# Second attention of a two-block transformer kernel: the second head's copy between the exponentials, two weight halves in two parts

**Profile.** How to read it: one execution, slowest core, us unless ns; L and a number is a source line. 1 busy time by engine, 2 the same in 40 slices (tenths; PEclk the granted TensorE clock), 3 DMA queues, 4 the chain that set the end, 5 groups by cost and what they waited for, 6 DMA issues and landing times.

```text
span 842.7 us, 13688 instructions
## 1 busy us (share of the span) xinstructions
PE 830.7 (99%) x5091; PEld 723.9 (86%) x5091; DVE 650.7 (77%) x914; ACT 485.6 (58%) x714; POOL 110.6 (13%) x128
## 2 busy tenths in 40 slices
PE   8999999999999999999999999999999999999997
PEld 8998989989888888889888888989776988888895
DVE  7786667777866555789788888789876788888885
ACT  5646775435444444466666656567676676566543
POOL 3222120000500000010212100001222011210100
PEclk9999999999999999999999999999999999999999
DMA  8962234556565556526555555534332545555521
GB/s 324 324 238 101 100 133 154 220 196 227 175 228 196 192 183 233 191 99 232 194 194 200 193 190 178 193 150 151 107 144 101 178 172 200 203 196 199 192 108 50
DMA packets 24997, 152.47 MB, mean 181 GB/s; under 512 B 2460, under 2 KB 3956, under 8 KB 9204
## 3 DMA queue, kind: packets, MB, share of 16 engines
q1 hardware_dynamic: 23440, 145.31, 48.3%
q10 hardware_dynamic: 1507, 6.50, 2.0%
HBM read 150.71 MB, written 1.09 MB: 180 GB/s over the span
## 4 chain that ended last, share of the span: by engine, by line
PE 72%; DVE 2%; issue 2%; ACT 1%; POOL 0%; DVEq 0%; POOLq 0%; ACTq 0%
PE ups L1217 19%; PE ups L1220 10%; PE downs L1150 7%; PE downs L1151 7%; PE downs L1152 7%; PE ups L1264 3%; PE ups L1146 2%; PE ups L1145 2%; PE ups L1144 2%; PE ups L1185 1%; PE ups L1818 1%; PE ups L1759 1%; PE ups L1156 1%; PE downs L1303 1%; PE downs L1305 1%
## 5 line engine op out<-in xcount | busy, mean ns | idle before, releaser
L1957 DVE TENSOR_TENSOR w_lo<-w,w_hi 128x2048 fp32r<-128x2048 f32 x133 | 314.9, 2371 | 60.9 <-ACT w_hi L736 58.5
L736 ACT ACTIVATE w_hi<-w 128x2048 fp32r<-128x2048 f32 x133 | 254.3, 1914 | 84.6 <-PE downs L1152 35.7
L1217 PE MATMUL ups<-x_both,w_hi 128*128 128x512 f32 x704 | 220.8, 395 | 0.0
L1220 PEld LDWEIGHTS ups<-x_both,w_lo 128*128 128x128 f32 x704 | 132.2, 188 | 31.0
L1220 PE MATMUL ups<-x_both,w_lo 128*128 128x256 f32 x704 | 138.3, 278 | 0.0
L1144 PE MATMUL ups<-x_both,w_hi 128*128 128x256 f32 x400 | 115.0, 287 | 0.0
L1145 PE MATMUL ups<-x_both,w_hi 128*128 128x256 f32 x400 | 113.1, 283 | 0.0
L1146 PE MATMUL ups<-x_both,w_lo 128*128 128x256 f32 x400 | 113.1, 283 | 0.0
L1217 PEld LDWEIGHTS ups<-x_both,w_hi 128*128 128x128 f32 x704 | 109.1, 189 | 2.0
L1150 PE MATMUL downs<-w_hi,mid 128*128 128x512 f32 x272 | 106.1, 390 | 0.0
L1151 PE MATMUL downs<-w_hi,mid 128*128 128x512 f32 x272 | 106.0, 390 | 0.0
(11 more groups left out here) (258 smaller groups left out, 1155.6 us busy)
## 6 DMA issues: line engine op xcount, KB each, us to landing
w<-w_stream SPq DMA_DIRECT2D x134, 1024.0 KB, 4.8
gates<-vec_store ACTq DMA_DIRECT2D x5, 1024.0 KB, 6.0
region<-rpb SPq DMA_DIRECT2D x2, 768.0 KB, 12.2
gates<-x_in SPq DMA_DIRECT2D x2, 512.0 KB, 4.1
con<-consts SPq DMA_DIRECT2D x1, 801.0 KB, 7.9
result<-res SPq DMA_DIRECT2D x3, 256.0 KB, 2.0
proj<-bands ACTq DMA_DIRECT2D x1, 544.0 KB, 3.9
gates<-vec_store ACTq DMA_DIRECT2D x1, 512.0 KB, 5.8
```

Source lines behind the costliest of these rows:

```text
L736: a.activation(hi_of(n), w32[s][:, :], ACT.Copy).then_inc(w_hi_ready, 1)
L1217: m(bank, w_hi[s][:, w], x_both[fill % 2][:, k, :, :], start=(k == 0), stop=False, skip_group_check=True)
L1220: ins = m(bank[:, T:2 * T], w_lo[s][:, w], x_hi[fill % 2][:, k, :], start=False, stop=(k == DC - 1), skip_group_check=True)
L1957: v.tensor_tensor(lo_of(n), w32[s][:, :], hi_of(n).bitcast(F32), ALU.subtract).then_inc(w_lo_ready, 1)
```

**Starting point.**

| | before |
|---|---|
| median of 3 runs | 845.1 us (844.67 to 845.28) |
| the profiled execution: own time | 844.49 us |
| the profiled execution: span of the trace | 842.7 us |
| TensorE busy (span) | 830.7 us, 99% |
| VectorE, ScalarE, GpSimd busy | 650.7, 485.6, 110.6 us |
| second attention in the span | about 594 to 648 us |

**Task.**

```python
def swa_sink_attention(q, kk, vv, sinks):
    ...
    s = jnp.einsum('bnqhgd,bnkhd->bnhgqk', qb, kk)
    ...
    s = jnp.where(valid[None, :, None, None], s, NEG_INF)
    m = jnp.maximum(jnp.max(s, axis=-1, keepdims=True), sink)
    p = jnp.exp(s - m)
    denom = jnp.sum(p, axis=-1) + jnp.exp(sink - m)[..., 0]
    o = jnp.einsum('bnhgqk,bnkhd->bnhgqd', p, vv) / denom[..., None]
    ...

            m = swa_sink_attention(q, kk, vv, sinks[j]) @ w_o[j]
        x = x + rms_norm(m, mix_post_g[layer])
```

**Change tried.** Two edits. In ScalarE's loop the copy of head 2p + 1 moves from behind the sink terms to a place between the exponentials of the next pair's two heads. On VectorE the lower halves of rounds 3 and 5 are each made in two instructions of 1024 columns; the totals of the next pair stand between them, and the semaphore `w_lo_ready` is counted up by the second. The wait for `w_hi_ready` stands before each part. Rounds 1 and 2 keep the order of before.

```diff
@@ ScalarE
                 probs_out(16 + 2 * p, P + T)
                 if p + 1 < 8:
                     exps2(2 * p + 2)
+                probs_out(16 + 2 * p + 1, P + T)
+                if p + 1 < 8:
                     exps2(2 * p + 3)
                     sinks2(p + 1)
-                probs_out(16 + 2 * p + 1, P + T)
                 if p == 0:
                     turned_copy(2, 6)
@@ VectorE
+            def split_columns(at, n, first, last):
+
+                dve.wait_ge(w_hi_ready, at.unit(n + 1))
+                return v.tensor_tensor(lo_of(n)[:, first:last], w32[n % RING][:, first:last],
+                                       hi_of(n)[:, first:last].bitcast(F32), ALU.subtract)
+
             def split(at, n):
 
-                s = n % RING
-                dve.wait_ge(w_hi_ready, at.unit(n + 1))
-                v.tensor_tensor(lo_of(n), w32[s][:, :], hi_of(n).bitcast(F32), ALU.subtract).then_inc(w_lo_ready, 1)
+                split_columns(at, n, 0, UNIT).then_inc(w_lo_ready, 1)
@@ VectorE, the loop over the pairs
-            DVE_SPLITS = {1: U_Q + 1, 2: U_Q + 2, 3: U_Q + 3, 5: U_WO}
+            DVE_SPLITS = {1: U_Q + 1, 2: U_Q + 2}
+            DVE_SPLITS_HALVED = {3: U_Q + 3, 5: U_WO}
...
-                if p in DVE_SPLITS:
-                    next_split(STRAIGHT, DVE_SPLITS[p])
-                if p + 1 < 8:
+                if p in DVE_SPLITS_HALVED:
+                    n = DVE_SPLITS_HALVED[p] + RING
+                    split_columns(STRAIGHT, n, 0, UNIT // 2)
                     totals(p + 1)
+                    split_columns(STRAIGHT, n, UNIT // 2, UNIT).then_inc(w_lo_ready, 1)
+                else:
+                    if p in DVE_SPLITS:
+                        next_split(STRAIGHT, DVE_SPLITS[p])
+                    if p + 1 < 8:
+                        totals(p + 1)
```

**Outcome.** About level: a run takes 0.17% more time than it did.

The changed kernel took 846.57 us (median of 18 runs) against 844.96 us for the kernel before on the same chip (18 runs): 1.6 us slower, ratio 1.0017 with a 95% interval of 1.0011 to 1.0024. The forecast was 846.5.

The account below looks back on a forecast made before the run. TensorE bounds the kernel, with 1.6 us of second-attention waits to win. Pair 7's transposes 1.40 us late turn profiled 844.5 into 845.9; the profile lies 0.6 under the runs' median, giving 846.5 us, range 844.2 to 847.9.

Parts of the forecast that it names:

- The bound: TensorE, busy for all but 12 us; only its second-attention waits for copies and GpSimd, 1.6 us, can be won.
- The chain: Pairs 0 to 7 followed through ScalarE, VectorE, GpSimd and TensorE: pair 4's transposes 0.49 late, pair 7's 1.40.
- the sum: Forecast's addition of delays up to pair 7: transposes 1.40 late, GpSimd's start to transposes 1.87 in pairs 4 and 6.
- The bound from above: Pairs 4 and 6: no overlap of subtraction and GpSimd's spans, 1.22 us extra each, adding 2 x 0.23 in all.
- the extra: Added time from GpSimd's start to the transposes in pairs 4 and 6: 0.99 us, between 0 and 1.22.
- the marks named to look for: Signs: normalise 2.7 us or more in pairs 4 and 6, span and second parts 1.4 to 1.6, copy wait gone.
- closed up to pair 3: VectorE's queue runs without idle time from its late first rotation, so pair 3's exponentials are at 619.24, not 619.05.
- Round 0's delay: Pair 0: ScalarE stands 0.44 us, sink terms come 0.83 later, VectorE's next rotation starts about 0.2 late.
- the range for turns: Main case, VectorE and GpSimd alternating instruction by instruction: 846.5 us, own range 845.5 to 847.3, chance 0.56.
- No collision: Rival: GpSimd has read its small spans before VectorE's second part starts; no change, 845.1 us, chance 0.18.
- GpSimd keeping the ports: Rival: GpSimd holds them through four spans, second parts wait 1.62 us; 2.5 us slower, 847.6, chance 0.14.
- All waits gone: Rival: TensorE's waits for the copies and GpSimd's probabilities vanish; 1.6 us off, 843.5, chance 0.12.

Follow-up runs that it names:

- the run with the gap: The change plus a fill of 192 unused columns on VectorE before the second part; 847.17 us against 845.31 for the kernel before.
- e5: Only the copy moved, in rounds 1 to 3 alone, weight halves whole as in the kernel before; 845.33 us against that kernel's 845.31.

**Why the prediction was right.**

**The bound.** That only TensorE's waits were in play held: busy time is the same to 0.3 us, and all of the loss is in the stretch followed. That the forecast of 846.5 met 846.57 so closely is partly luck: the loss was 1.61 where 1.40 was forecast, and the kernel before took 844.96 beside it, not 845.1.

**The chain.** Set from pair 0's first transposes on (forecast less 598.14, measured less 598.63):

| step | forecast | measured |
|---|---|---|
| round 0: moved copy starts | 2.23 | 2.25 |
| GpSimd starts pair 4 | 23.95 | 23.97 |
| pair 4's transposes | 25.82 | 25.92 |
| pair 5's | 31.06 | 31.17 |
| GpSimd starts pair 6 | 35.31 | 35.42 |
| pair 6's | 37.18 | 37.37 |
| GpSimd starts pair 7 | 41.43 | 41.62 |
| pair 7's | 42.31 | 42.50 |

The loss at pair 7 is 1.59 instead of 1.40. Of the 0.19, 0.16 are two times the same term: GpSimd's start to the transposes is 1.95 in the collided pairs (622.60 to 624.55, 634.05 to 636.00), where the sum had 1.87. The bound from above, with 1.22 instead of 0.99 for the extra, wasn't reached: it was 1.07. The full lock of the Trainium skill (SBUF — State Buffer, section "SBUF: two separate sides") would have it at 1.22, and would let the one that starts first go on. The rows differ from it in both: 0.14 of the part's 1.21 was hidden, and GpSimd, whose row starts first, is the one that stood. That the loser stands for nearly the whole of the other's instruction is what they share.

**Where a step was wrong without changing the sum.** The sum let GpSimd's first span pass and VectorE's part wait for it, since GpSimd's row starts 0.08 ahead. It is the other way round: the part lasts its 1.21, and the first span stands from its start. Wait and work come to nearly the same length in either order, so the total was spared: in the run with the gap, which has the order that was forecast, GpSimd's start to the transposes is 1.84 (622.09 to 623.93). Of the marks named to look for, parts of 1.4 to 1.6 us did not appear. Pair 2's wait for GpSimd of 0.45 us was not foreseen either; it costs nothing further on, as pair 4's start at GpSimd came within 0.02 of the forecast.

Two readings were not right. VectorE's queue doesn't run closed up to pair 3; it stood for 1.70 us just before that round, as it did in the kernel before, waiting for ScalarE's attention output:

```profile
618.50 0.42 DVE L2109 TENSOR_TENSOR x_both<-downs,x_both 128x256 fp32r<-128x256 f32 x1 [1.70 <-ACT x_both L816]
```

Round 0's delay came through all the same, by way of ScalarE's queue: pair 4's exponentials in round 3 start 0.23 late from pair 0 on (21.14 against 20.91), where the sum had 0.19. And it was not only work with a PSUM input that ran beside GpSimd before; these two rows of the kernel before, with SBUF inputs alone, begin within the normalise of pairs 4 and 2, which lasted 1.62 even so:

```profile
623.88 0.36 DVE L2545 TENSOR_SCALAR small<-small,neg_sink 128x2 f32<-128x2 f32 x1
```

```profile
610.48 0.71 DVE L2519 TENSOR_TENSOR proj<-proj,gates 128x512 f32<-128x512 f32 x1
```

The lower end of the range for turns, 845.5, is not the sum of what stands beside it: 846.5 less 0.9 less 0.3 is 845.3. Nothing hangs on it here.

**The rivals.** No collision: excluded by 2.70 and 2.71. GpSimd keeping the ports: excluded by the parts' 1.21 and by the run with the gap. All waits gone: the wait for the copies did go, but e5 shows it comes back as a wait for GpSimd unless the sums come earlier.

**What to carry to other kernels.**

Before an instruction with two SBUF inputs is put behind the one that releases GpSimd, look in the trace for a place where the two engines already met: the stretched row gives the price, and cutting the instruction may, as here, only move the wait from ahead of the release to behind it. In a loop through several engines, ask in each round whether another wait covers what the moved work pushes back; here the same copy cost nothing in three rounds and 0.8 us when it was moved in all.

**What the runs showed of the hardware that was not expected.**

GpSimd's row started 0.08 us before VectorE's part, and still GpSimd was the one to wait (1444 ns for a span of 372). With 0.29 us between the starts the first span passed (371 ns) and the next one waited (1443 for one of 478). So the order of the starts in the rows doesn't tell who goes first when they lie this close. Where between 0.08 and 0.29 us it turns was not tried.
